# Rounding and subtracting each 1 MB expert slab in one instruction instead of two halves

**Profile.** How to read it: one execution, slowest core, us unless ns; L and a number is a source line. 1 busy time by engine, 2 the same in 40 slices (tenths; PEclk the granted TensorE clock), 3 DMA queues, 4 the chain that set the end, 5 groups by cost and what they waited for, 6 DMA issues and landing times.

```text
span 2192.8 us, 27793 instructions
## 1 busy us (share of the span) xinstructions
PE 2009.3 (92%) x9338; PEld 1550.0 (71%) x9338; DVE 1355.3 (62%) x1984; ACT 1087.4 (50%) x1497; POOL 83.3 (4%) x154
## 2 busy tenths in 40 slices
PE   6899789998899999997978586999999999999997
PEld 1688455455778888876855465788888878787885
DVE  1343666654432342344545754889898988989896
ACT  2323456323232312223234423787787877777784
POOL 0000000430000000000000410000000000000000
PEclk9899799999999999998998687999999999999999
DMA  8223025544122232323310002999999999999994
GB/s 285 89 88 122 3 95 180 186 154 154 58 66 89 82 120 68 105 68 120 96 58 1 0 1 74 323 348 346 338 359 333 373 321 355 337 354 340 353 345 185
DMA packets 290078, 404.03 MB, mean 184 GB/s; under 512 B 13648, under 2 KB 221648, under 8 KB 290000
## 3 DMA queue, kind: packets, MB, share of 16 engines
q1 hardware_dynamic: 290000, 402.99, 55.0%
HBM read 401.89 MB, written 1.05 MB: 184 GB/s over the span
## 4 chain that ended last, share of the span: by engine, by line
PE 82%; DVE 8%; ACT 5%; issue 2%; DMA 2%; SPq 0%; DVEq 0%; POOL 0%; ACTq 0%; PEldq 0%
PE acc L649 32%; PE acc L716 30%; PE acc L746 4%; PE tmp L727 2%; PE tmp L962 1%; PE tmp L631 1%; DVE small L1797 1%; PE tmp L746 1%; DMA raw<-w_mod 1%; PE tmp L741 1%; ACT probs L1331 1%; PE acc L904 1%; PE tmp L643 1%; PE tmp L972 1%; PE acc L991 1%
## 5 line engine op out<-in xcount | busy, mean ns | idle before, releaser
L1544 DVE TENSOR_TENSOR w_lo<-raw,w_hi 128x1024 fp32r<-128x1024 f32 x528 | 626.9, 1222 | 84.4 <-ACT w_hi L1151 79.1
L1151 ACT ACTIVATE w_hi<-raw 128x1024 fp32r<-128x1024 f32 x528 | 544.8, 1058 | 124.1 <-PE acc L649 64.5
L716 PE MATMUL acc<-w_hi,hT_hi 128*128 128x512 f32 (+3 forms) x864 | 330.9, 383 | 21.1 <-PEq L410 15.4
L716 PE MATMUL acc<-w_lo,hT_hi 128*128 128x512 f32 (+3 forms) x864 | 328.9, 381 | 0.0
L716 PE MATMUL acc<-w_hi,hT_lo 128*128 128x512 f32 (+3 forms) x864 | 328.3, 380 | 0.0
L387 DVE TENSOR_TENSOR w_lo<-raw,w_hi 128x2048 fp32r<-128x2048 f32 (+2 forms) x86 | 188.0, 2197 | 211.1 <-ACT w_hi L384 210.6
L384 ACT ACTIVATE w_hi<-raw 128x2048 fp32r<-128x2048 f32 (+2 forms) x86 | 156.8, 1840 | 311.9 <-PE acc L716 292.6
L649 PE MATMUL acc<-w_hi,hg_hi 128*128 128x512 f32 x704 | 282.7, 402 | 6.2 <-DVE w_lo L1544 6.2
L649 PE MATMUL acc<-w_hi,hg_lo 128*128 128x512 f32 x704 | 276.0, 392 | 0.0
L649 PE MATMUL acc<-w_lo,hg_hi 128*128 128x512 f32 x704 | 275.7, 392 | 0.0
L716 PEld LDWEIGHTS acc<-w_hi,hT_hi 128*128 128x128 f32 x864 | 164.5, 190 | 51.7 <-PEq L410 16.0
(11 more groups left out here) (291 smaller groups left out, 2590.3 us busy)
## 6 DMA issues: line engine op xcount, KB each, us to landing
raw<-moe_w_gate SPq DMA_DIRECT2D x176, 512.0 KB, 5.7
raw<-moe_w_up SPq DMA_DIRECT2D x176, 512.0 KB, 6.2
raw<-moe_w_down SPq DMA_DIRECT2D x176, 512.0 KB, 5.1
raw<-w_mod SPq DMA_DIRECT2D x96, 512.0 KB, 4.8
raw<-w_in SPq DMA_DIRECT2D x40, 512.0 KB, 4.6
raw<-ffn_w_gate SPq DMA_DIRECT2D x22, 512.0 KB, 4.1
raw<-ffn_w_up SPq DMA_DIRECT2D x22, 512.0 KB, 5.1
raw<-ffn_w_down SPq DMA_DIRECT2D x20, 512.0 KB, 5.1
```

The source lines that it names most:

```text
L716: mm = nc.tensor.matmul(acc[t][:, 0:bb - a], st[:, k, t * P:(t + 1) * P], wt[:, kk, a:bb], start=(s == 0 and kk == 0 and st is stat_hi and ...
L1151: nc.scalar.activation(e_half(w_hi, q, half), e_half(raw, q, half), ACT.Copy).then_inc(*sig("e_hi").did((q, half)))
L1544: tt(e_half(w_lo, q, half), e_half(raw, q, half), e_half(w_hi, q, half).bitcast(F32), ALU.subtract).then_inc(*sig("e_lo").did((q, half)))
```

**Old kernel.**

| what | value |
|---|---|
| median of three runs | 2195.13 us (2192.89 to 2195.8) |
| span of the profiled execution; its busy PE, DVE and ACT | 2192.8 us; 92%, 62%, 50% |
| expert stage, from the first slab's products to the last | about 1375 to 2175 us, 264 slabs |
| PE busy in each 50 us stretch from 1380 to 2130 us | 49.84 to 50.00 us |
| DMA rate and share in 1680 to 1730 us | 340 GB/s, 1.06 |
| PE waiting for `w_lo` in the expert stage | 6.2 us, once |
| ACT waiting for transfers of gate, up and down there | 16.8, 28.1 and 13.2 us |
| issue of one transfer on SP's queue | 0.37 us |

**Reference program.**

```python
def swiglu(h, w_gate, w_up, w_down):
    return (jax.nn.silu(h @ w_gate) * (h @ w_up)) @ w_down

def moe_swiglu(h, router, w_gate, w_up, w_down):
    ...
    gates = jnp.einsum("nk,nke->ne", top_w, jax.nn.one_hot(top_idx, N_EXPERTS, dtype=jnp.float32)).astype(h.dtype)
    out = jnp.zeros_like(t)
    for e in range(N_EXPERTS):
        out = out + gates[:, e:e + 1] * swiglu(t, w_gate[e], w_up[e], w_down[e])
    return out.reshape(B, L, D)
```

**Modification.** ACT waits for both transfers of a slab and rounds all 2048 columns by one instruction. DVE subtracts them by one instruction. The semaphores `e_hi` and `e_lo` count slabs instead of halves, and both transfers into a slot wait for the whole of the slot's last slab to be subtracted.

```diff
                     back, turn = (q - RING, item) if q >= RING else (q - RING + E_SLABS, item - 1)
+                    sp.wait_ge(*sig("e_lo").turn(back, turn))
                     for half, name in enumerate(("gate", "up")):
-                        sp.wait_ge(*sig("e_lo").turn((back, half), turn))
...
-                        pe.wait_ge(*sig("e_lo").turn((q, 1), item))
+                        pe.wait_ge(*sig("e_lo").turn(q, item))
...
                         for half in range(2):
                             act.wait_ge(*e_loaded_at(q, half, item))
-                            nc.scalar.activation(e_half(w_hi, q, half), e_half(raw, q, half), ACT.Copy).then_inc(*sig("e_hi").did((q, half)))
+                        nc.scalar.activation(w_hi[:, e_slot(q), :], raw[:, e_slot(q), :], ACT.Copy).then_inc(*sig("e_hi").did(q))
...
-                        for half in range(2):
-                            dve.wait_ge(*sig("e_hi").turn((q, half), item))
-                            tt(e_half(w_lo, q, half), e_half(raw, q, half), e_half(w_hi, q, half).bitcast(F32), ALU.subtract).then_inc(*sig("e_lo").did((q, half)))
+                        dve.wait_ge(*sig("e_hi").turn(q, item))
+                        tt(w_lo[:, e_slot(q), :], raw[:, e_slot(q), :], w_hi[:, e_slot(q), :].bitcast(F32), ALU.subtract).then_inc(*sig("e_lo").did(q))
```

**Predicted.** PE sets the pace, 3.03 us a slab, until the raw loop (0.5 + 5.1 + 1.84 + 2.20 + 0.3 = 9.9 us, 3.3 a slab) exceeds it, adding about 65 us: 2258 us, range 2200 to 2305.

**After the run.** Run time went up by 5.2%.

| | before | after |
|---|---|---|
| median of four runs | 2194.48 us (2192.89 to 2195.8) | 2307.63 us (2305.59 to 2310.69) |
| span of the profiled execution | 2192.8 us | 2303.7 us |

The ratio is 1.0518, with a 95% interval of 1.0503 to 1.0533: 113 us slower.

The account below looks back on a forecast made before the run.

Parts of the forecast that it names:

- Direction: Whole kernel: slower, chance 0.82, against same 0.14 and faster 0.04.
- shorter busy time on ACT and DVE counts for nothing: Expert stage: 528 half instructions become 264 whole ones, but ACT and DVE have room, so this alone gains nothing.
- the loop through a slot of raw: Expert stage: transfer, rounding and subtraction grow from 8.5 to 9.9 us; three slots at PE's pace allow 9.1 us.
- PE would begin to wait for `w_lo`: Expert stage: with the loop 0.25 us a slab over today's pace, PE starts waiting for w_lo.
- the queue would move less: Expert stage: the transfer queue runs below the 340 GB/s it moved before the change.
- The length of the new loop: Slot of raw: 0.5 issue, 5.1 landing, 1.84 + 2.20 rounding and subtraction, 0.3 semaphores; 9.9 us, 3.3 a slab.
- a lightly loaded queue, 5.1 us: Transfers into raw: the second, issued about 0.5 us behind the first, was taken to land in 5.1 us.
- 1.84 + 2.20 us: Loop terms for whole slabs: ACT's rounding 1.84 us, DVE's subtraction 2.20 us.
- Landings as slow as today's 6.2 us: Worse case for transfers into raw: landings stay at 6.2 us and the loss is over 100 us.
- the strongest way to no change: Transfers: landings shrink to about 4 us, the loop stays under 9.1 us, PE hides it, 2193 us; same had chance 0.14.
- 0.25 us a slab over today's pace, times 264 about 65 us: Expert stage, 264 slabs: the loop's 3.3 us a slab against the stage's 3.03 costs about 65 us.
- the gather's pauses would leave slack: Expert stage: slack left by the longer gather pauses makes the loss smaller; no size given.

**Why the prediction was wrong.**

The main cause: the rounding and the subtraction of a whole slab lie one after the other behind the landing of the second transfer, so one turn of a slot of raw (transfer, rounding, subtraction) takes about 10.0 us over three slots, 3.32 us a slab in the gate and up part. Before, the slabs came at 2.91 us there and PE needs 2.85. With the second transfer of each slab left out of the changed kernel it took 2201.47 us, with a fourth slot of raw 2238.71 us, with the rounding put back to halves 2238.59 us, against 2307.63 us.

- Direction, right. The prediction said that shorter busy time on ACT and DVE counts for nothing and that the loop through a slot of raw becomes longer than PE's pace allows. Busy time did fall, by 40 us on ACT and 22 on DVE, and the kernel became slower by 113 us. That PE would begin to wait for `w_lo` and that the queue would move less came too: the group of products in which PE waits most lost 52.2 us instead of 6.2, and the queue moved about 300 GB/s instead of some 345.
- The length of the new loop, right: forecast 9.9 us or 3.3 a slab, measured 3.32 on average and 10.4 us in the turn that was looked at. Landings were taken from a lightly loaded queue, 5.1 us, and were 5.1 us in the median. Two terms were a little small, and it did not matter: rounding and subtraction were taken as 1.84 + 2.20 us from groups that mix several shapes, and were 1.92 + 2.29. "Landings as slow as today's 6.2 us" did not come, and the strongest way to no change, landings of 4 us, neither: of the two transfers of a slab the first landed in 4.1 us and the second, which ends the wait, in 5.1. With the second left out the one that stayed landed in 3.6 us. The Trainium skill (DMA: Bandwidth & Descriptors, "Anatomy of one DMA — SWDGE (gpsimd) path") fits a transfer that GpSimd issues by about 2.0 us plus its bytes at 436 GB/s, which makes an estimate of 3.2 us for 512 KB. The transfers here are issued on SP's queue, and the measured 3.6 us is near it.
- The step that failed is the term "0.25 us a slab over today's pace, times 264 about 65 us". It set the loop's 3.3 us against 3.03, the stage's mean over 800 us, and held that the gather's pauses would leave slack. But the mean holds the pauses of each expert, at its sums and at the gather for the next, and they mostly add to the loop instead of hiding it: the step behind the fourth slab of an expert was 6.3 us before and 6.6 after, and only the one at the gather shrank, from 6.1 to 4.2 us. The right measure is the pace between the pauses, 2.91 us by the subtractions and 2.85 by PE's chain (5.47 + 0.22 us for two slabs), which the prediction had read but left out of this term. The term came out as 0.42 us a slab, 110 us over 264 slabs: 7.2 us an expert in the gate and up part, 3.7 in the down part and 2.9 at the start.
- Left out: the start of an expert, 16.5 instead of 13.6 us for the first four slabs, 2.9 of the 13.8 us an expert. Before, ACT and DVE had room to run ahead of PE: the first four slabs followed each other in 7.3 us, and then came the pause. After, the fourth slab has to wait for a whole turn of the first one's slot, 9.9 us on average and 10.1 in the chain of waits below, and the same pause comes on top. The first lines show one thing more: ACT's table load (ACT_TABLE_LOAD, 1.3 us; the lines 1710.21 and 1710.30), during which PE lost nothing before, now stands bare in the chain between the landing and the rounding of an expert's first slab.

```profile
1705.18 4.96 DMA raw<-moe_w_up
1710.18 0.03 issue
1710.21 0.09 ACT L1151
1710.30 1.21 issue
1711.50 1.93 ACT w_hi L1151
...
1713.45 2.30 DVE w_lo L1543
...
1716.38 5.13 DMA raw<-moe_w_up
...
1721.60 1.93 ACT w_hi L1151
...
1723.55 0.06 DVE w_lo L1543
```

- The change's parts do not weigh alike. The wait of both transfers for the whole slab cost nothing that can be measured alone (2197.65 against 2195.84 us). ACT's whole rounding alone cost 94 us, and DVE's whole subtraction with the wait, ACT by halves, 43 us; together they cost 113, so they do not add up. Halves pay because the stages overlap: the first half is rounded and subtracted while the second lands, and only 1.06 + 1.22 us stay behind the landing instead of 1.92 + 2.29.
- What merging saves is small. One instruction of 2048 columns took 200 ns less than two of 1024 on ACT (2 x 1058 against 1916) and 152 ns less on DVE (2 x 1222 against 2292), on engines that were not the limit. The Trainium skill (VectorE: DVE Perf Modes, "The TRN2 errata — SBUF-src ops pay a fixed extra latency per instruction") says that both engines pay a fixed cost for each instruction that reads SBUF; the two differences agree with a cost of that kind.

**What to carry to other kernels.**

Where a ring of buffers feeds the bounding engine, add up one turn of a slot, from release through issue, landing and each stage to the next release, divide it by the number of slots, and set it against the bounding engine's pace between its pauses, not against the stage's mean. Splitting an instruction costs a fixed 0.15 to 0.2 us here, but takes half its length out of the turn, and half that of the next stage if that is split too. On an engine that is itself the limit the fixed cost would count in full, which no run here tried. When a turn is close to the pace, an engine that is half idle (ACT was busy for 46% of the slower kernel) is still on the path.

**What the runs showed of the hardware.**

The same queue with the same transfers of 512 KB had two rates. In the kernel with four slots of raw, busy time by stretch (us, then PE, PEld, DVE, ACT and POOL busy, the granted clock of PE, DMA share, GB/s):

```profile
1725.00:1730.00 5.00, 5.00 (x24) 3.88 (x23) 4.20 (x5) 3.37 (x5) 0.00 (x0) 1.00 1.09 348
...
1755.00:1760.00 5.00, 5.00 (x24) 3.87 (x23) 5.00 (x5) 4.00 (x3) 0.00 (x0) 1.00 1.02 407
```

The first stretch moves gate and up, whose rows are 256 columns (1 KB) each, the second down, with rows of 1024 columns (4 KB): 348 against 407 GB/s, both with the DMA engines fully busy. So a gate and up slab needs 3.0 us of the queue, more than PE's 2.85, and the kernel before, whose queue ran at 347 to 349 GB/s from 1700 to 1730 us while PE never waited, held PE's pace there on the lead that it had from the pauses. This second limit lies just beside the first: with four slots of raw, seven slabs in a row came at 3.0 us. It explains only about 1 us of the 4.7 us that the gate and up part of an expert still lost there; 4.2 us lie at and right behind the slabs whose slot still came round after three, and the last step gained 0.4. That the length of the rows is what sets the rate was not tested.

The granted clock was 1.00 in both stretches, PE's higher level of 2.4 GHz. It plays a small part in the loss. The same stretch of the kernel before and of the kernel after:

```profile
1680.00:1730.00 50.00, 50.00 (x225) 40.02 (x224) 46.77 (x55) 39.20 (x53) 0.00 (x0) 1.00 1.06 340
...
1680.00:1730.00 50.00, 46.65 (x205) 36.23 (x205) 37.38 (x30) 32.30 (x26) 0.00 (x0) 0.97 0.92 310
```

Before, the clock stayed at 1.00 through the whole expert stage. After, it fell to 0.50, the lower level of 1.2 GHz, three times for 3.4 us, at 1604, 1717 and 1945 us, each time within 2 us after PE had stood idle for about 2 us at the start of an expert, though not after every such pause; a product took 628 to 632 ns instead of about 390 ns there. Half of three times 3.4 us, about 5 us, is the most that this can be of the 113 us (an estimate).
